# One convolution product in every second beat of the first sweeps, instead of four at the end of every second group

### What is the reference?

```python
h = rmsnorm(x, norm_g)
q, k, v, z_a, lr_f, lr_b, b_gate, c_gate, h_c, z_c = split(h @ w_in)
g_f = log_sigmoid(lr_f @ w_gk_f + b_gk_f) / 16          # g_b in the same way
o = gla(q, k, v, g_f) + flip(gla(flip(q, k, v, g_b), strict))
y_a = o * rsqrt(mean(o * o) + EPS) * gla_norm_g * silu(z_a)
u = c_gate * h_c
conv = conv_w[0] * u[t-1] + conv_w[1] * u[t] + conv_w[2] * u[t+1] + conv_b
y_c = b_gate * conv * silu(z_c)
out = rmsnorm(x + concat(y_a, y_c) @ w_out, final_g)
```

### What was edited?

`parts_of_beats` gives the room for conv products in each beat. In the first sweeps of heads 0 to 2, the third and fourth beats of every second group carried two products each (Z, H and then C, B of one unit). Now every beat of odd number, the second and the fourth of each group, carries one. A sweep still has 16 products, and the second sweeps keep theirs. A unit now takes two groups: Z and H come in the second and fourth beats of groups 0, 2, 4 and 6, C and B in the second and fourth beats of groups 1, 3, 5 and 7.

```diff
@@ -50,7 +50,7 @@
 def parts_of_beats():
     room = [2] * 32
     for h in range(NH):
-        room += [2 if h < 3 and (i // 4) % 2 == 1 and i % 4 >= 2 else 0 for i in range(NT)]
+        room += [1 if h < 3 and i % 2 == 1 else 0 for i in range(NT)]
         room += [(2 if i % 2 == 0 else 1) if h < 3 else 0 for i in range(NT)]
     parts = [(u, p) for u in range(NU) for p in (Z, H, C, B)]
     out, at = [], 0
```

### What does the profiler show before the change?

How to read it: one execution, slowest core, us unless ns; L and a number is a source line. 1 busy time by engine, 2 the same in 40 slices (tenths; PEclk the granted TensorE clock), 3 DMA queues, 4 the chain that set the end, 5 groups by cost and what they waited for, 6 DMA issues and landing times.

```text
span 1201.7 us, 25611 instructions; the slowest of 8 cores (1195.2 to 1201.7 us)
## 1 busy us (share of the span) xinstructions
PE 1146.8 (95%) x5968; PEld 553.2 (46%) x6088; DVE 748.3 (62%) x1350; ACT 694.8 (58%) x1802; POOL 467.7 (39%) x760
## 2 busy tenths in 40 slices
PE   5999999999999999999999999999999899999996
PEld 3445444444544444444444444544444344444443
DVE  4666766655767666577776665767766355554553
ACT  5667556665557766565666666567687333333332
POOL 4555454444443444444444444434456311111110
PEclk9999999999999999999999999999999899999998
DMA  9874051114663311166523114544354866676652
GB/s 225 179 186 149 21 95 43 40 54 85 126 136 78 71 40 41 53 124 136 116 58 76 39 42 84 117 109 90 66 133 144 264 200 205 218 212 213 201 203 88
DMA packets 127760, 143.07 MB, mean 119 GB/s; under 512 B 50944, under 2 KB 100224, under 8 KB 127104
## 3 DMA queue, kind: packets, MB, share of 16 engines
q1 hardware_dynamic: 115232, 107.54, 32.5%
q0 software_dynamic: 12384, 33.89, 12.8%
HBM read 101.87 MB, written 46.14 MB: 123 GB/s over the span
## 4 chain that ended last, share of the span: by engine, by line
PE 78%; DMA 6%; ACT 6%; issue 6%; DVE 3%; POOL 1%; DVEq 0%; ACTq 0%; SPq 0%; another core or an unknown queue 0%; POOLq 0%
PE pb L308 27%; PE pb L489 16%; PE pb L400 15%; PE pb L383 4%; PE pb L366 4%; PE pb L499 3%; DMA xt<-x 2%; DMA wc<-wcv 2%; PE pb L412 1%; ACT pb L599 1%; PE pb L466 1%; DMA t_scratch<-zc 1%; PE pb L435 1%; DMA ystg<-ytok 1%; PE pb L471 1%
## 5 line engine op out<-in xcount | busy, mean ns | idle before, releaser
L308 PE MATMUL pb<-hT,wc 128*128 128x512 bf16 x1989 | 466.2, 379 | 6.4 <-DMA wc<-wcv 3.4
L308 PEld LDWEIGHTS pb<-hT,wc 128*128 128x128 bf16 x2040 | 194.7, 98 | 216.5 <-issue 9.8
L400 PE MATMUL pb<-whvz_sb,hT 128*128 128x512 bf16 x995 | 237.4, 379 | 1.4
L489 PE MATMUL pb<-hT 128*128 128x512 bf16 x877 | 200.5, 383 | 1.0
L400 PEld LDWEIGHTS pb<-whvz_sb,hT 128*128 128x128 bf16 x1024 | 98.1, 98 | 107.1 <-issue 0.6
L489 PEld LDWEIGHTS pb<-hT 128*128 128x128 bf16 x896 | 88.3, 99 | 107.3 <-issue 3.1
L871 DVE SCALAR_TENSOR_TENSOR s<-s,Dall,pb 128x256 f32<-128x256 f32 x240 | 113.9, 475 | 36.4 <-PE pb L412 22.1
L682 ACT ACTIVATE attm<-pb 128x128 bf16<-128x128 f32 x128 | 35.2, 275 | 165.5 <-PE pb L445 157.8
L1124 POOL TENSOR_SCALAR sst<-s,Dall 128x256 bf16<-128x256 f32 x124 | 61.1, 495 | 175.8 <-DVE s L871 142.5
L1135 POOL TENSOR_SCALAR s2c<-s,Dall 128x256 bf16<-128x256 f32 x124 | 68.0, 548 | 151.8 <-DVE s L871 134.5
L1141 POOL TENSOR_TENSOR zc<-zc,sgz 128x512 f32<-128x512 f32 x64 | 95.4, 1491 | 68.1 <-ACT sgz L675 67.8
(11 more groups left out here) (115 smaller groups left out, 1818.5 us busy)
## 6 DMA issues: line engine op xcount, KB each, us to landing
xt<-x SPq DMA_DIRECT2D x32, 512.0 KB, 5.6
x<-x SPq DMA_DIRECT2D x32, 512.0 KB, 4.2
out<-r POOLq DMA_DIRECT2D x32, 512.0 KB, 3.2
t_scratch<-zc SPq DMA_DIRECT2D x56, 256.0 KB, 2.0
t2i<-t_scratch SPq DMA_DIRECT2D x112, 128.0 KB, 2.9
wc<-wcv POOLq DMA_DIRECT2D x32, 256.0 KB, 7.8
hT<-yT_scratch SPq DMA_DIRECT2D x8, 1024.0 KB, 10.0
yT_scratch<-yc SPq DMA_DIRECT2D x48, 128.0 KB, 3.2
```

Of the source, the lines that this page charges most:

```text
L308: ins = e.matmul(pb[p][:, :], lhsT=wc[c % 2][p][:, k, :], rhs=h_grp(g, k), start=(k == 0), stop=(k == KC - 1))
L400: ins = e.matmul(pb[bank][:, :], lhsT=h_blk(n, k), rhs=whvz[:, k, :], start=(k == 0), stop=(k == KC - 1))
L489: ins = e.matmul(pb[bank][:, :], lhsT=yt_c(t // 4, c, c + 1)[:, 0, (t % 4) * 128:(t % 4 + 1) * 128], rhs=wo_t(c)[:, half * 512:(half + 1) ...
```

### What were the times without the change?

| what | value |
|---|---|
| time, median of 3 runs | 1206.48 us (1205.06 to 1209.29) |
| profiled execution, its own time | 1203.28 us |
| profiled execution, span of the slowest core | 1201.7 us |
| PE (TensorE matmul) busy | 1146.8 us, 95% |
| DVE (VectorE) / ACT (ScalarE) / POOL (GpSimd) busy | 62% / 58% / 39% |
| PE busy in the stretch 180 to 200 us, first sweep of the first head | 19.90 of 20.00 us |
| PE busy in the stretch 200 to 220 us | 19.78 of 20.00 us |
| PE busy in the stretch 220 to 240 us | 19.69 of 20.00 us |
| granted TensorE clock in these stretches | 1.00 |

### Faster or slower?

The kernel now needs 3.6% more time.

| | before | changed |
|---|---|---|
| time, median | 1206.09 us | 1250.51 us |
| ratio | 1 | 1.0357, 95% interval 1.0334 to 1.0379 |
| span of the profiled execution, slowest core | 1201.7 us | 1249.1 us |
| median span and clock of die 0; of die 1 | 1199.1 us, 0.996; 1198.5 us, 0.997 | 1244.5 us, 0.989; 1242.0 us, 0.991 |

A forecast was written before the change was run, and what follows sets the result against it. TensorE was taken to bound the first sweeps, so new waits reach the end nearly whole: 19 (C) + 13 (H) - 2, about 30 us more, giving 1236.5 us, range 1226 to 1244.

The forecast's parts named there:

- The C wait: Second beat of groups 1, 3, 5, bank 2: C waits about 2.1 us for VectorE's second q reading, 9 times, 19 us.
- The H wait: Fourth beat of groups 0, 2, 4, bank 1: H waits 1.5 us for ScalarE's backward gate reading, 9 times, 13 us.
- 2 us back: First sweeps: waits of gates on Z go away; with some easier state steps, perhaps 2 us less.
- The weights: Earlier use of the third channel block's weights should cost at most 1 us, once.
- The strongest other side: First sweeps: waits only take up later delays, smoother VectorE and ScalarE load removes others; about 1203 us; within 0.3%: 3 in 100.
- The sum: First sweeps: 19 us for C plus 13 us for H minus 2 us back, about 30 us more.

### Why was the prediction wrong in size and right in direction?

**The main cause.** The change put two of the convolution's products right behind another writer of their PSUM bank: C behind q_proj in bank 2, and H behind the gate products (`gates`) in bank 1. TensorE, which bounds these sweeps, must wait there until the bank has been read, 9 times each. With both of them moved by one beat, and still one product in a beat, the kernel took 1196.9 us (0.9935 of the kernel before); with them in place it took 1250.5 us (1.0357). The two positions cost 0.042 of the time, some 51 us, and hide a gain of 8 us that the spread placement brings.

**The C wait, right in size, in part by luck.** The forecast was that C waits 2.1 us for VectorE's second reading of q, 9 times, 19 us. The trace has 18.8 us in 9 waits. But the size holds only together with the H wait, and the forecast did not look at how the two hang together: with the C collision alone C waited 3.5 us each time, and the kernel took 1242.7 us. ScalarE's list then runs without a pause from the gates to the z activation that VectorE's list waits for ahead of q; the H wait gives it time to catch up. With two of its activations taken out of that stretch C waited 2.5 us and the kernel took 1231.8 us.

**The H wait, right.** The forecast was that H waits 1.5 us for ScalarE's reading of the backward gate, 9 times, 13 us; measured are 12.2 us in 9 waits. With the H collision alone the kernel took 1227.1 us.

**"2 us back", wrong.** The forecast was that the waits of the gate products for Z, the conv product of the gates' other bank, go away, and that with easier state steps 2 us come back. In the first sweeps the kernel before had no such wait: the view of waits lists 1.3 us in 3 waits, all in the second sweeps, and they stayed. The change made 9 new ones in the first sweeps, 0.44 us each, 4.0 us in all. Z is now a beat earlier on TensorE, but it is the last work on TensorE of its beat, and VectorE reads it in the next one behind q, k, a z copy and a state step. That z copy hangs, over ScalarE, on the third beat's v/z product, and this beat carries no conv product now, so only one more v/z product of TensorE stands between that one and the gates; in the pair of groups around 207 us of core 0 TensorE's last matmul ahead of the gates ended at 206.60, VectorE's reading at 206.78, and the gates started at 207.04. The forecast looked at where Z is written and not at where in VectorE's list it is read. With H one beat earlier, between Z and the gates, the 9 waits are gone. The other part of the term came true: the other waits of TensorE in the first sweeps, among them one of 1.1 us for a state step in each, fell from 4.8 us to about 1. The term as a whole is then about nothing, where it stood at 2 us back.

**The clock, left out of the sum: the step that failed most.** The forecast took TensorE to go on at full speed after each wait. In core 0, six stretches behind these waits ran part of their matmuls at a granted clock of 1.2 GHz instead of 2.4: eight took 2.77 us instead of 1.89, and the next eight 2.74. With filler matmuls in the waits, which end as before, the clock stayed at 1.00 and the time fell from 1.0357 to 1.0301: 6.7 us were the clock. The Trainium skill, "TensorE: Matmul & The Clock Gate", section "A second HAM failure mode: psum-queue depth-cycling", describes micro-idles between groups of matmuls that make the clock swing, while the median matmul stays at its full-speed duration and the loss is paid between the bursts. The trace agrees on the median: here is the v/z product of the changed kernel, min/median/max in ns:

```profile
L400 PE MATMUL pb<-whvz_sb,hT x1024: 376/379/634, 156.0 to 983.3; 128*128 128x512 bf16 x171
```

Its median is 379 ns as before the change, its maximum 634 instead of 390. The idles here were waits of 1.25 to 2.07 us.

**The weights, about right.** At most 1 us was allowed for the third channel block's earlier use; the waits for weights went from 3.4 to 3.9 us in all.

**The strongest other side.** It held that the waits only take up delays that TensorE would meet anyway, and that a smoother load removes the few waits left, for a time of 1203 us. Half of it is true: without the collisions the spread placement gave 8 us, more than the 4.8 us of waits that the profile listed in the first sweeps, partly because gaps of 0.2 us ahead of state products, in beats that carry no conv product, count in no line of waits. But the waits for the two banks did not take up delays that would have come anyway; they came on top.

**The sum.** Against the kernel before, the three first sweeps of core 2 grew by 43.4 us, nearly the whole loss. C starts 2.23 us later behind its state product than an unhindered product does, and H 1.54 us later behind the gates: 33.8 us in 18 places (in core 0) where 32 were forecast. The view of waits lists 31.0 of them, as it counts only from the end of the last matmul, by when the next would have been under way. The new waits for Z and the waits that went cancel, where 2 us back were forecast. The clock took 6.3 us in core 2, and 10.0 in core 0, where nothing was forecast. The remaining 3 us fit short gaps on TensorE that no line of waits counts (below).

From the kernel without collisions to the changed one it is 51 us: 33.8 us by the late starts of C and H, 4.0 us by the gates' waits for Z and 6.7 us by the clock, together 44.5. The rest of 6.5 us fits the short gaps, about 0.7 us in each of the 9 pairs of groups: from the state product of a third beat to that of the fourth the filler kernel takes 2.05 us where the one without collisions has, its conv product of 1.73 us taken off, 1.83.

The costs do not add up one by one. Against the kernel without collisions the C collision alone costs 46 us and the H collision alone 30, but both together 51, as each C wait is 1.4 us shorter beside H (13 us in all), and as the low clock costs 10.0 us in core 0 with both, against some 9 to 14 with C alone and 8 to 12 with H alone.

### What carries over to other kernels?

Before a product is moved, list who else writes its buffer in that beat and where in the reader's list the reading stands, not only where the product is issued: the two waits found in this way were sized within a tenth. Look, too, whether a wait that is to be saved is in the trace at all: the waits for Z were not in these sweeps. Then ask what the wait relieves or triggers elsewhere, as removing one of two waits in the same chain may only lengthen the other (3.5 us instead of 2.1). When a placement is slower, move the colliding parts by one beat before the idea is dropped: here that turned 1250.5 us into 1196.9.

### What was not expected of the hardware?

On a TensorE that was busy otherwise, the granted clock fell from 2.4 to 1.2 GHz behind waits of 1.25 to 3.5 us. Two products of eight matmuls then lost 0.88 and 0.85 us; another one, behind a wait of 3.5 us, took 3.57 us instead of 1.89. It did not fall behind each such wait: in the changed kernel six of core 0's 18. Five of the six followed the H wait, where the wait of the gates for Z of 0.44 us comes just before, with two matmuls between; one followed a C wait of 2.07 us. With the C collision alone, and C waits of 3.5 us, they stood behind five of nine in core 0 and seven of nine in core 6. What decides in which of them it falls was not tried.
